# Half of the gathered-key products summed by ScalarE instead of VectorE

## The chip, the cores and the metric

The kernel runs on one core of a Trainium2 chip. The metric is the device time of one execution in microseconds (us); for several runs the median is given.

## The reference, cut to what matters

The program is one step of a decoder layer with two kinds of tokens: 1024 prompt tokens and 8 x 8 sample tokens. The change touches the sample tokens' sparse attention alone. An indexer chooses 256 keys for each sample token, the keys are gathered from a paged cache, and each of the 4 heads needs its dot product with the query:

```python
_, idx = lax.top_k(score, top_k)                       # 256 of 8200 keys for each sample token
k_sel, v_sel = gather_kv(idx)                          # rows of 4 heads x 128
logits = jnp.einsum('bthd,btkhd->bthk', q, k_sel) * (DH_B ** -0.5) + bias
```

So there are 64 tokens x 256 keys x 4 heads of dot products over 128 numbers. The layer's other branch (a short convolution, SiLU and a normalisation of its q and k, all on prompt tokens) and the merge gates (a projection and a sigmoid) are worked out in the same stretch of the program.

## The kernel before, in words

The program is split into phases with a barrier at the end of each. The first phase, which ends at line 1081, is the one that matters; its end (`end_phase`) lets no engine go on before all are done. The order of work on each engine is written out by hand: each engine runs its own instruction list from top to bottom, and semaphores tie the lists together. The last part of the first phase, from about 945 us of the span to its end, has these lists:

- **GpSimd (POOL), `gather_rows`, lines 330 to 355.** The 64 x 256 keys come in 16 groups of 8 slots; a slot is 128 gathered rows of 512 numbers, one for each partition, so a group is 128 x 8 x 512. Two buffers KG[0] and KG[1] take the even and the odd groups. For group k the queue waits until group k-2, which lay in the same buffer, has been used up (line 345), copies the indices (lines 341 and 347), starts a broadcast load of four query rows (line 455), and issues eight indirect DMAs (line 352).
- **VectorE (DVE), lines 1064 to 1078.** For group k `key_products(k)` waits for the queries and the keys, and runs 32 fused instructions (line 1040), one for each slot and head: 128 columns multiplied by the query and summed into one column of `lgs`. The last of them releases the buffer (s_kgu). Between the groups stand the pieces of the other branch: `normalise(n)` (line 1058) behind groups 2, 3, 4, 5, 7, 8, 9 and 10 for n = 0 to 7, and `conv(n)` (lines 1049 to 1054) behind group n-2 for n = 2 and 3, n-1 for n = 4 to 7, and n for n = 8 to 11.
- **TensorE (PE), lines 627 to 630.** Gate chunks 6 to 15 (line 600), each into one of two PSUM buffers, so that chunk g waits for the output of chunk g-2; behind chunks 7 to 14 stand the sums for the normalisation (line 623).
- **ScalarE (ACT), lines 742 to 751.** For each gate chunk g from 6 to 15: `gate_out(g)`, which takes the chunk out of PSUM through a sigmoid (lines 359 and 361); for g from 7 to 14 `root(g-7)` (a logarithm and an exponential, lines 738 and 740), which `normalise` waits for; and then the SiLUs that SILU_AFTER lists under g (line 727, with a square at line 734 for n under 8). `silu(n)` waits for `conv(n)`. Sigmoid, SiLU, and logarithm with exponential need different tables, so there are table loads between them.
- **SyncE (SP), lines 408 to 427.** Stores the gate chunks, loads the convolution's inputs, and stores its outputs.

```python
SILU_AFTER = {6: (2,), 7: (3,), 9: (4,), 10: (5,), 11: (6,), 12: (7,), 14: (8,), 15: (9, 10, 11)}
def conv_at(n):
    return n - 2 if n < 4 else n - 1 if n < 8 else n
```

Of the kernel before, what the change touches and what calls it, by code (L numbers as in the profile page):

```python
# [17 lines left out]
ALU = mybir.AluOpType  # L18
ACT = mybir.ActivationFunctionType
# [7 lines left out]
H, DH = 4, 128  # L27
# [20 lines left out]
A_CH = 3 * H  # L48
# [78 lines left out]
def program(nc, a, o, s):  # L127

    with ExitStack() as ctx:
# [19 lines left out]
        def sems(name, n):  # L149
            return [sem(f"{name}{k}") for k in range(n)]  # L150
# [19 lines left out]
        def take(n):  # L170
            top[0] += n
            return top[0] - n
# [23 lines left out]
        lgs = at(take(512), 512)  # L196
# [68 lines left out]
        KG = [at(z + 4096, 4096).rearrange("p (n d) -> p n d", d=512), at(kg2, 4096).rearrange("p (n d) -> p n d", d=512)]  # L265
        QBC = [at(pg + b * 2048, 2048) for b in range(2)]
        QKS = at(take(512), 512).rearrange("p (c t) -> p c t", t=NS)
        ISC = [at(take(8), 8, I32) for b in range(2)]
        PDM = at(take(4), 4)
# [21 lines left out]
        s_seek, s_cnt, s_low, s_flip = sem("candidates"), sem("candidates_counted"), sem("candidate_too_high"), sem("bits_to_flip")  # L291
        s_thr, s_side = sem("thresholds"), sem("sides")
        s_kgi, s_kgm, s_kgu = sems("keys_in", 2), sems("keys_times_queries", 2), sems("keys_summed", 2)
        N_SEEK = BITS + 1
        s_qbc = sems("queries_in", 2)
        s_ci, s_cv, s_cva, s_cvo = sems("conv_in", 3), sem("conv_done"), sem("conv_silu"), sems("conv_stored", 4)
# [3 lines left out]
        GATES_FIRST = 6  # L300
        NORMED = 2 * H

        ROOT_AFTER = 7
        SILU_AFTER = {6: (2,), 7: (3,), 9: (4,), 10: (5,), 11: (6,), 12: (7,), 14: (8,), 15: (9, 10, 11)}
        LOAD_AFTER = {5: (0, 1, 2, 3, 4), 6: (5,), 7: (6,), 9: (7,), 10: (8,), 11: (9, 10), 13: (11,)}
        STORE_AFTER = {8: (0,), 9: (1,), 10: (2, 3), 12: (4,), 13: (5,), 14: (6, 8), 15: (7, 9, 10, 11)}
        assert sorted(sum(SILU_AFTER.values(), ())) == list(range(2, A_CH))
        assert sorted(sum(LOAD_AFTER.values(), ())) == sorted(sum(STORE_AFTER.values(), ())) == list(range(A_CH))
        N_OUT = 4 * N_A + NT + 1 + 2

# [16 lines left out]
            def settle(self):  # L327
                self.eng.wait_ge(self.s, self.n)

        def gather_rows(pool, own, ring, cache, s_in, s_u, isc, pdm, beside=None):  # L330

            own(pool.memset(pdm, 0.0))  # L334
            for b in range(2):
                own(pool.memset(ring[b], 0.0))
            n0 = own.n

            def carry(k):
                pool.wait_ge(own_g, i * 6 + (n0 + k))  # L340
                pool.tensor_tensor(pdm[:, 2:4], pdm[:, 0:2], pdm[:, 0:2], ALU.add).then_inc(own_g, 1)

            with pool.Fori(0, 8) as i:
                for b in range(2):
                    pool.wait_ge(s_u[b], i)
                    carry(3 * b)
                    pool.tensor_copy(isc[b], idx_cache[:, bass.ds(i * 16 + 8 * b, 8)]).then_inc(own_g, 1)
                    carry(3 * b + 2)
                    if beside:
                        beside(i, b)  # L350
                    for n in range(8):
                        pool.indirect_dma_start(out=ring[b][:, n, :], out_offset=None, in_=a[cache],  # L352
                                                in_offset=bass.IndirectOffsetOnAxis(ap=isc[b][:, n:n + 1], axis=0),
                                                bounds_check=CK_ROWS - 1, oob_is_err=False).then_inc(s_in[b], 16)
            own.n = n0 + 48
# [13 lines left out]
        with nc.Block() as block:  # L369
# [66 lines left out]
            @block.gpsimd  # L436
            def _(pool):
                own = Own(pool, own_g)
                pool.dma_start(PTI, a["PTI"]).then_inc(s_pt, 16)

                pool.wait_ge(s_pix, 1)
                for j in range(8):
                    for g in range(4):
                        if j:
                            pool.wait_ge(s_ktp, 2 * (4 * (j - 1) + g) + 2)
                        n = g * 8 + j
                        pool.indirect_dma_start(
                            out=PG[g].rearrange("p o n -> p (o n)"), out_offset=None, in_=a["CI"],
                            in_offset=bass.IndirectOffsetOnAxis(ap=PIX[:, n:n + 1], axis=0),
                            bounds_check=CI_ROWS - 1, oob_is_err=False).then_inc(s_pg[g], 16)  # L450

                pool.wait_ge(s_idx, 1)

                def load_queries(i, b):
                    pool.dma_start(QBC[b], s["QS"][bass.ds(i * 8 + 4 * b, 4), :].rearrange("q n -> (q n)")
                                   .partition_broadcast(P)).then_inc(s_qbc[b], 16)
                pool.wait_ge(s_qso, 32)
                gather_rows(pool, own, KG, "CK", s_kgi, s_kgu, ISC, PDM, load_queries)
                counts["pool"] = own.n

            @block.tensor
# [171 lines left out]
            def _(act):  # L633
                own = Own(act, own_a)
# [12 lines left out]
                for c in range(5):  # L647
                    b = (c + 1) % 2
# [52 lines left out]
                def gate_out(g):  # L701
                    act.wait_ge(s_sto[g % 4], 16 * (N_A + g // 4))
                    act.wait_ge(s_gp, g + 1)
                    thirds_out(act, STG[g % 4], g % 2, ACT.Sigmoid).then_inc(s_gat, 1)
# [8 lines left out]
                n = 0  # L713
                for step in range(N_SEEK):
                    count(step)
                    for n in range(out_by(step), out_by(step + 1)):
                        projection_out(n)
                for n in range(out_by(N_SEEK), N_OUT):
                    projection_out(n)
                act.wait_ge(s_thr, 1)  # L720
                for i in TILES:
                    act.activation(SCP[i], SCP[i], ACT.Sign, scale=-1.0, bias=CAND[:, i:i + 1],
                                   accum_out=CNT[:, i:i + 1]).then_inc(s_side, 1)

                def silu(n):
                    act.wait_ge(s_cv, n + 2)
                    act.activation(CV[n % 4], CV[n % 4], ACT.Silu).then_inc(s_cva, 1)
                    if n < NORMED:
                        if n >= 4:
                            act.wait_ge(s_qkn, n - 3)  # L730
                        if n == 3:
                            act.wait_ge(s_qso, 32)
                        act.wait_ge(s_cva, n + 1)
                        act.activation(SQ[n % 4], CV[n % 4], ACT.Square).then_inc(s_sqa, 1)

                def root(n):
# [2 lines left out]
                    act.wait_ge(s_nrt, n + 1)  # L739
                    act.activation(SQ[n % 4], SQ[n % 4], ACT.Exp, scale=-0.5).then_inc(s_nme, 1)  # L740

                for g in range(GATES_FIRST):
                    gate_out(g)
                silu(0)
                silu(1)
                for g in range(GATES_FIRST, 16):
                    gate_out(g)
                    if 0 <= g - ROOT_AFTER < NORMED:
                        root(g - ROOT_AFTER)
                    for n in SILU_AFTER.get(g, ()):  # L750
                        silu(n)
                counts["act"] = own.n

            @block.vector
            def _(dve):
                own = Own(dve, own_v)
# [6 lines left out]
                for j in range(8):  # L763
                    last = dve.tensor_scalar(PIX.rearrange("p (g j) -> p g j", j=8)[:, :, j], PIF, float(j), None, ALU.add)
# [16 lines left out]
                for h in range(HI):  # L781
                    src = QI[DI * (h % 2):DI * (h % 2) + DI, h // 2, SEQ:T].rearrange("p (b t) -> p b t", t=DEC_T)
                    for par in range(2):
                        c0 = par * NS + h * DEC_T
                        last = dve.tensor_copy(QB[par * DI:par * DI + DI, :, c0:c0 + DEC_T], src)
# [7 lines left out]
                for par in range(2):  # L793
                    last = dve.tensor_tensor(WLT[0:NS, par * NS:(par + 1) * NS].rearrange("p (h t) -> p h t", t=DEC_T),
                                             ws[0:NS, NT, :].unsqueeze(2).to_broadcast([NS, HI, DEC_T]),
                                             C("BEQ", NS)[:, 64:128].rearrange("p (h t) -> p h t", t=DEC_T), ALU.mult)
# [7 lines left out]
                for b in range(DEC_B):  # L804
                    last = dve.tensor_scalar(CM[:, b, :], CM[:, b, :], WCOL[:, b:b + 1], None, ALU.mult)
# [147 lines left out]
                for b in range(3):  # L953
                    last = dve.memset(CI[b][:, 0:3], 0.0)
# [77 lines left out]
                def key_products(kg):  # L1032
                    i, b = kg // 2, kg % 2
                    dve.wait_ge(s_qbc[b], i * 16 + 16)
                    dve.wait_ge(s_kgi[b], i * P + P)
                    for n in range(8):
                        for h in range(H):
                            head = KG[b][:, n, h * DH:(h + 1) * DH]
                            at_col = i * 64 + 32 * b + 4 * n + h
                            last = dve.tensor_tensor_reduce(head, head, QBC[b][:, n // 2 * 512 + h * DH:n // 2 * 512 + (h + 1) * DH], 1.0, 0.0,  # L1040
                                                            ALU.mult, ALU.add, lgs[:, at_col:at_col + 1])
                    last.then_inc(s_kgu[b], 1)
# [32 lines left out]
                dve.wait_ge(s_qkn, NORMED)  # L1075
                for b in range(2):
                    dve.wait_ge(s_kgu[b], 8)
                own.settle()
                counts["dve"] = own.n

# [45 lines left out]
        s_qkv, s_in = sems("tile_pair_in", 4), sem("tile_pairs_in")  # L1126
# [1526 lines left out]
```

## Time and profile before

| what | value |
|---|---|
| median of 3 runs | 2981.34 us (2981.24 to 2982.09) |
| the profiled execution's own time | 2983.22 us |
| its span in the trace | 2981.5 us |
| busy shares of the whole span | PE 84%, DVE 58%, ACT 32%, POOL 20% |
| first gather of keys issued | 955.44 us |
| last key product starts | 1182.0 us |

The span is cut into stretches when it is read: shares over the whole span say little about the stretch from 955 to 1182 us, in which the gathered keys are used. In a timeline row the first number is the start in us from the span's start, the second the duration in us; the bracket at its end is the idle time ahead of it on its engine and what ended it. In a row that groups instructions, the numbers behind the bar are the busy us, the mean ns of one, and the idle us before them with what ended it.

### The profile page before, as it was taken

How to read it: one execution, taken by the hardware profiler on the slowest of the kernel's cores; microseconds unless marked ns; L12 is line 12 of the kernel's file. 1: busy time of each engine (PE TensorE's matmuls, PEld its weight loads, DVE VectorE, ACT ScalarE, POOL GpSimd, SP SyncE). 2: the span in 40 equal slices, each digit the busy share in tenths (PEclk: the TensorE clock that was granted, in tenths of full speed). 3: DMA queues.
4: the chain of work that ended last, by engine and by line, in shares of the span. 5: the costliest groups of instructions: out<-in, count | busy, mean ns of one | idle time of the engine just before them, and what ended most of it. 6: DMA issues, size and time to landing. Idle time of an engine off the chain costs nothing. (4 is left out here: it accounts for less than half of the span.)

```text
span 2981.5 us, 39739 instructions
## 1 busy us (share of the span) xinstructions
PE 2500.8 (84%) x15070; PEld 2009.9 (67%) x15070; DVE 1717.7 (58%) x2962; ACT 956.6 (32%) x1507; POOL 609.4 (20%) x618
## 2 busy tenths in 40 slices
PE   6989999999678980788784488899699999969997
PEld 3744466665245550688772356899599999969996
DVE  1032799999998786545545346543554445534444
ACT  2022644444431551222204234121322223214443
POOL 0011000000002775232233476211000000002221
PEclk9889999999889995799855689899799999989998
DMA  4033011111113987200003765330211111133111
GB/s 179 4 120 106 1 59 66 66 66 58 68 56 135 320 328 243 96 0 0 4 1 127 238 183 143 140 154 1 70 65 65 65 65 65 65 124 147 39 39 60
DMA packets 75306, 285.10 MB, mean 96 GB/s; under 512 B 11376, under 2 KB 18032, under 8 KB 68944
## 3 DMA queue, kind: packets, MB, share of 16 engines
q1 hardware_dynamic: 44176, 168.80, 15.4%
q0 software_dynamic: 30752, 113.65, 11.7%
q8 instruction: 56, 0.92, 0.1%
q10 hardware_dynamic: 288, 1.44, 0.1%
q14 instruction: 34, 0.28, 0.0%
HBM read 228.48 MB, written 55.44 MB: 95 GB/s over the span
## 5 line engine op out<-in xcount | busy, mean ns | idle before, releaser
L2304 PE MATMUL psum<-up_parts 128*128 128x272 f32 x4224 | 530.1, 288 | 27.9 <-DVE up_parts L2359 27.9
L2304 PEld LDWEIGHTS psum<-up_parts 128*128 128x128 f32 x4224 | 529.9, 188 | 28.7 <-issue 28.7
L473 PE MATMUL psum<-base,rest 128*128 128x364 f32 (+1 forms) x1392 | 429.8, 470 | 18.0 <-DVE base L770 14.0
L473 PEld LDWEIGHTS psum<-base,rest 128*128 128x128 f32 x1392 | 265.2, 191 | 182.4 <-issue 22.1
L2476 PE MATMUL psum<-down_parts 128*128 128x272 f32 x2112 | 272.7, 291 | 33.5 <-DVE down_parts L2529 26.7
L2476 PEld LDWEIGHTS psum<-down_parts 128*128 128x128 f32 x2112 | 269.4, 189 | 36.8 <-DVE down_parts L2529 27.2
L600 PE MATMUL psum<-base,rest 128*128 128x364 f32 (+1 forms) x768 | 241.1, 474 | 17.9 <-ACT rest L691 13.0
L709 ACT ACTIVATE rest<-rest 128x384 bf16<-128x384 f32 (+2 forms) x192 | 184.3, 963 | 162.2 <-DVE rest L881 159.8
L600 PEld LDWEIGHTS psum<-base,rest 128*128 128x128 f32 x768 | 147.5, 192 | 111.7 <-ACT rest L691 13.4
L2131 PE MATMUL psum<-merge_parts 128*128 128x272 f32 x1536 | 198.0, 292 | 19.9 <-POOL merge_parts L2124 13.9
L2131 PEld LDWEIGHTS psum<-merge_parts 128*128 128x128 f32 x1536 | 197.6, 192 | 20.3 <-POOL merge_parts L2124 14.1
L2529 DVE TENSOR_TENSOR down_parts<-down,down_parts 128x1088 fp32r<-128x1088 f32 x88 | 114.2, 1299 | 157.8 <-ACT down_parts L2494 157.8
L2324 ACT ACTIVATE up<-psum 128x816 f32<-128x816 f32 x44 | 37.5, 853 | 384.4 <-PE psum L2304 384.4
L2389 DVE TENSOR_SCALAR up<-up 128x16 f32 (+1 forms) x44 | 7.7, 176 | 255.3 <-ACT up L2326 255.3
L856 DVE MAX8 rest<-rest 128x8 f32<-128x4160 f32 x32 | 143.8, 4495 | 5.9 <-issue 5.8
L352 POOL DMA_INDIRECT rest<-in_CK,rest x128 | 137.5, 1074 | 39.0 <-issue 38.1
L1040 DVE CUSTOM_DVE_ANT_0 rest<-rest 128x128 f32<-128x128 f32 x512 | 111.9, 287 | 55.6 <-DMA rest<-in_CK,rest 55.6
L352 POOL DMA_INDIRECT rest<-in_CV,rest x128 | 134.7, 1052 | 43.6 <-issue 42.2
L859 DVE FIND_INDEX8 rest<-rest 128x8 uint32<-128x4160 f32 x32 | 143.5, 4486 | 0.0
L860 DVE MATCH_REPLACE8 rest<-rest 128x4160 f32<-128x4160 f32 x32 | 143.2, 4476 | 0.0
L334 POOL MEMSET rest<- 128x4 f32 x2 | 0.7, 369 | 667.4 <-DVE base L1029 650.6
L2398 DVE SCALAR_TENSOR_TENSOR up<-up,base 128x1104 f32<-128x1104 f32 x88 | 120.5, 1369 | 12.0 <-DVE up L2398 1.5
(399 smaller groups left out, 3706.6 us busy)
## 6 DMA issues: line engine op xcount, KB each, us to landing
rest<-in_WG SPq DMA_DIRECT2D x11, 2048.0 KB, 8.9
up<-in_WUP SPq DMA_DIRECT2D x44, 512.0 KB, 4.5
tmp_PR<-rest SPq DMA_DIRECT2D x40, 544.0 KB, 2.7
rest<-tmp_QS POOLq DMA_DIRECT2D x16, 1024.0 KB, 7.1
tmp_H<-base POOLq DMA_DIRECT2D x22, 544.0 KB, 4.8
down<-in_WDN SPq DMA_DIRECT2D x8, 1408.0 KB, 5.9
merge<-tmp_PR SPq DMA_DIRECT2D x16, 544.0 KB, 4.7
rest<-tmp_PR SPq DMA_DIRECT2D x12, 512.0 KB, 5.6
```

The lines of the kernel that those rows point to most:

```text
L352: pool.indirect_dma_start(out=ring[b][:, n, :], out_offset=None, in_=a[cache], in_offset=bass.IndirectOffsetOnAxis(ap=isc[b][:, n:n + 1], ...
L473: last = pe.matmul(PP[b][:, c0:c0 + n], weights(k), rhs(k)[:, t0:t0 + n], start=(k == 0), stop=(k == K - 1))
L600: last = pe.matmul(PP[g % 2][:, c0:c0 + n], WB[w][:, k, c * P:(c + 1) * P], XN[:, k, t0:t0 + n], start=(k == 0), stop=(k == KD - 1))
L709: last = act.activation(SEEN[i], SCP[i], ACT.Sign, scale=SIGN[:, i:i + 1], bias=CAND[:, i:i + 1], accum_out=CNT[:, i:i + 1])
L856: own(dve.max(M8, SC))
L859: own(dve.max_index(MI8, M8, SC))
L860: own(dve.match_replace(SC, M8, SC, MARK))
L2131: last = pe.matmul(PB[m][:, c0:c0 + TG], weights(wp), inputs(ip)[:, t0:t0 + TG], start=(k == 0 and n == 0), stop=(k == K - 1 and n == 2))
L2304: last = pe.matmul(PB[m][:, c0:c0 + TG], WUP[wp][b][:, k, m * P:(m + 1) * P], XP[xp][:, k, t0:t0 + TG], start=(k == 0 and n == 0), stop=(k ...
L2398: ins = dve.scalar_tensor_tensor(out=out, in0=pad[:, j:j + OUTW], scalar=w, in1=out, op0=ALU.mult, op1=ALU.add)
L2476: last = pe.matmul(PB[m][:, c0:c0 + TG], WDP[wp][b][:, m * P:(m + 1) * P], HP[hp][b][:, t0:t0 + TG], start=(k == 0 and n == 0), stop=(k == ...
L2529: dve.tensor_tensor(HP[1][b], HH[:, k, :], HP[0][b], ALU.subtract).then_inc(s_hl[b], 1)
```

## The change

Of the eight slots of a group, VectorE multiplies the even four with plain instructions over 512 columns (all four heads at once, in place), and raises a new count (s_kgm). ScalarE, in a new function `key_sums(kg)`, waits for that count and sums the products with 16 copies, one for each slot and head, 128 columns each, in place, with the accumulator output going to the column of `lgs`; the last raises another new count (s_kga). The odd four slots stay on VectorE's fused instruction. GpSimd now waits for both releases of a buffer before it gathers into it again, and VectorE waits for both at the end of the phase.

On ScalarE's list `key_sums(0)` to `key_sums(8)` stand ahead of `gate_out(7)` to `gate_out(15)`. `key_sums(9)` follows `silu(9)` and `silu(10)`, `silu(11)` is moved behind it, and `key_sums(10)` to `key_sums(15)` end the list.

```diff
-        SILU_AFTER = {6: (2,), 7: (3,), 9: (4,), 10: (5,), 11: (6,), 12: (7,), 14: (8,), 15: (9, 10, 11)}
+        SILU_AFTER = {6: (2,), 7: (3,), 9: (4,), 10: (5,), 11: (6,), 12: (7,), 14: (8,), 15: (9, 10)}
...
                 for b in range(2):
                     pool.wait_ge(s_u[b], i)
+                    if s_u2:
+                        pool.wait_ge(s_u2[b], i)
...
+                def key_sums(kg):
+                    i, b = kg // 2, kg % 2
+                    act.wait_ge(s_kgm[b], i + 1)
+                    for n in range(0, 8, 2):
+                        for h in range(H):
+                            head = KG[b][:, n, h * DH:(h + 1) * DH]
+                            at_col = i * 64 + 32 * b + 4 * n + h
+                            last = act.activation(head, head, ACT.Copy, accum_out=lgs[:, at_col:at_col + 1])
+                    last.then_inc(s_kga[b], 1)
...
                 for g in range(GATES_FIRST, 16):
+                    if g > GATES_FIRST:
+                        key_sums(g - GATES_FIRST - 1)
                     gate_out(g)
                     if 0 <= g - ROOT_AFTER < NORMED:
                         root(g - ROOT_AFTER)
                     for n in SILU_AFTER.get(g, ()):
                         silu(n)
+                key_sums(9)
+                silu(11)
+                for kg in range(10, 16):
+                    key_sums(kg)
...
                     dve.wait_ge(s_kgi[b], i * P + P)
-                    for n in range(8):
+                    for n in range(0, 8, 2):
+                        q = QBC[b][:, n // 2 * 512:(n // 2 + 1) * 512]
+                        last = dve.tensor_tensor(KG[b][:, n, :], KG[b][:, n, :], q, ALU.mult)
+                    last.then_inc(s_kgm[b], 1)
+                    for n in range(1, 8, 2):
                         for h in range(H):
...
                 for b in range(2):
                     dve.wait_ge(s_kgu[b], 8)
+                    dve.wait_ge(s_kga[b], 8)
```

## Rows read from the trace of the kernel before

**Rows 1.** Busy time by stretch, 958 to 1183 us: PE, PEld, DVE, ACT, POOL, clock, DMA.

```profile
958.00:1183.00 225.00, 149.93 (x478) 90.05 (x476) 167.97 (x1082) 90.85 (x88) 166.13 (x187) 0.85 0.86 302
```

**Rows 2.** Groups of instructions by line, 958 to 1184 us: key products, POOL's carry, SiLU, normalisation.

```profile
L1040 DVE CUSTOM_DVE_ANT_0 rest<-rest 128x128 f32<-128x128 f32 x512 | 111.9, 287 | 55.6 <-DMA rest<-in_CK,rest 55.6
...
L341 POOL TENSOR_TENSOR rest<-rest 128x2 f32<-128x2 f32 x30 | 20.0, 665 | 7.0 <-DVE base L1040 5.2
...
L727 ACT ACTIVATE rest<-rest 128x1024 f32<-128x1024 f32 x11 | 11.6, 1057 | 57.7 <-DVE rest L1054 57.7
...
L1058 DVE TENSOR_TENSOR rest<-rest 128x1024 f32<-128x1024 f32 x8 | 9.7, 1215 | 0.0
```

**Rows 3.** Timeline of POOL: first instruction of groups 2, 7, 10, 14 and 15.

```profile
978.67 0.46 POOL L341 TENSOR_TENSOR rest<-rest 128x2 f32<-128x2 f32 x1 [0.66 <-DVE base L1040]
...
1050.24 1.15 POOL L341 TENSOR_TENSOR rest<-rest 128x2 f32<-128x2 f32 x1
...
1091.80 0.93 POOL L341 TENSOR_TENSOR rest<-rest 128x2 f32<-128x2 f32 x1 [0.87 <-DVE base L1040]
...
1148.42 0.20 POOL L341 TENSOR_TENSOR rest<-rest 128x2 f32<-128x2 f32 x1
...
1160.52 0.21 POOL L341 TENSOR_TENSOR rest<-rest 128x2 f32<-128x2 f32 x1
```

**Rows 4.** Timeline of DVE: conv 2, then first products of groups 1, 7, 10, 15.

```profile
978.34 0.74 DVE L1049 TENSOR_SCALAR rest<-rest,base 128x1024 f32<-128x1024 f32 x1
...
983.19 0.29 DVE L1040 CUSTOM_DVE_ANT_0 rest<-rest 128x128 f32<-128x128 f32 x1
...
1067.67 0.29 DVE L1040 CUSTOM_DVE_ANT_0 rest<-rest 128x128 f32<-128x128 f32 x1 [0.57 <-DMA rest<-in_CK,rest]
...
1112.32 0.29 DVE L1040 CUSTOM_DVE_ANT_0 rest<-rest 128x128 f32<-128x128 f32 x1 [1.85 <-DMA rest<-in_CK,rest]
...
1175.45 0.29 DVE L1040 CUSTOM_DVE_ANT_0 rest<-rest 128x128 f32<-128x128 f32 x1 [5.03 <-DMA rest<-in_CK,rest]
```

**Rows 5.** Line 1040 by itself: ns min/median/max, first and last start in us.

```profile
L1040 DVE CUSTOM_DVE_ANT_0 rest<-rest x512: 276/283/358, 971.4 to 1182.0; 128x128 f32<-128x128 f32 x171
```

**Rows 6.** Timeline of ACT: silu 2, gate 7, root 0, silu 3.

```profile
983.28 1.06 ACT L727 ACTIVATE rest<-rest 128x1024 f32<-128x1024 f32 x1 [17.28 <-DVE rest L1054]
...
985.44 1.28 ACT L359 ACT_TABLE_LOAD   x1
...
987.90 1.28 ACT L738 ACT_TABLE_LOAD   x1
...
992.70 1.28 ACT L727 ACT_TABLE_LOAD   x1
995.16 1.06 ACT L727 ACTIVATE rest<-rest 128x1024 f32<-128x1024 f32 x1 [1.18 <-DVE rest L1054]
```

**Rows 7.** Timeline of PE: the sums behind gate chunk 7.

```profile
976.69 1.88 PE L623 MATMUL psum<-rest,base 128*128 128x512 f32 x4
```

**Rows 8.** Groups of instructions by shape, whole span: the nearest relatives of the new ones.

```profile
L1611 DVE TENSOR_TENSOR rest<-rest 128x512 f32<-128x512 f32 x8 | 5.5, 685 | 0.0
...
L1464 ACT ACTIVATE rest<-rest 128x512 f32 x8 | 5.0, 621 | 2.8 <-PE psum L1382 1.6 <-DVE rest L1580 1.2
...
L1464 ACT ACTIVATE rest<-rest 128x256 f32<-128x256 f32 x1 | 0.4, 417 | 1.1 <-DVE rest L1676 1.1
...
L1933 ACT ACTIVATE rest<-rest 128x128 f32<-128x128 f32 x4 | 1.6, 401 | 4.1 <-DVE rest L2022 4.0
```

**Rows 9.** Timeline of ACT: an accumulating activation and the read behind it.

```profile
404.28 0.71 ACT L709 ACTIVATE rest<-rest 128x384 bf16<-128x384 f32 x1
404.88 0.20 ACT L709 ACTIVATION_READ_ACCUMULATOR rest<-rest 128x1 f32 x1
```

**Rows 10.** Timeline of ACT: an exponential, then a plain copy.

```profile
1204.04 0.63 ACT L1459 ACTIVATE rest<-rest 128x512 f32<-128x512 f32 x1
1205.90 0.63 ACT L1464 ACTIVATE rest<-rest 128x512 f32 x1 [1.24 <-DVE rest L1580]
```

More of the change, by code:

```diff
@@ L293, in program @@
         s_kgi, s_kgm, s_kgu = sems("keys_in", 2), sems("keys_times_queries", 2), sems("keys_summed", 2)
+        s_kga = sems("keys_summed_by_act", 2)
         N_SEEK = BITS + 1
@@ L303, in program @@
         ROOT_AFTER = 7
-        SILU_AFTER = {6: (2,), 7: (3,), 9: (4,), 10: (5,), 11: (6,), 12: (7,), 14: (8,), 15: (9, 10, 11)}
+        SILU_AFTER = {6: (2,), 7: (3,), 9: (4,), 10: (5,), 11: (6,), 12: (7,), 14: (8,), 15: (9, 10)}
         LOAD_AFTER = {5: (0, 1, 2, 3, 4), 6: (5,), 7: (6,), 9: (7,), 10: (8,), 11: (9, 10), 13: (11,)}
         STORE_AFTER = {8: (0,), 9: (1,), 10: (2, 3), 12: (4,), 13: (5,), 14: (6, 8), 15: (7, 9, 10, 11)}
-        assert sorted(sum(SILU_AFTER.values(), ())) == list(range(2, A_CH))
+        assert sorted(sum(SILU_AFTER.values(), ())) == list(range(2, A_CH - 1))
         assert sorted(sum(LOAD_AFTER.values(), ())) == sorted(sum(STORE_AFTER.values(), ())) == list(range(A_CH))
@@ L328, in settle, with gather_rows @@
                 self.eng.wait_ge(self.s, self.n)
-        def gather_rows(pool, own, ring, cache, s_in, s_u, isc, pdm, beside=None):
+        def gather_rows(pool, own, ring, cache, s_in, s_u, isc, pdm, beside=None, s_u2=None):
             own(pool.memset(pdm, 0.0))
@@ L457, in _ @@
                 pool.wait_ge(s_qso, 32)
-                gather_rows(pool, own, KG, "CK", s_kgi, s_kgu, ISC, PDM, load_queries)
+                gather_rows(pool, own, KG, "CK", s_kgi, s_kgu, ISC, PDM, load_queries, s_kga)
                 counts["pool"] = own.n
```

## The prediction

> **What bounds the kernel now.** I read the busy time of the stretch first, then the groups of instructions in it, then the timelines of the engines side by side. From 958 to 1183 us, 225 us, VectorE is the busiest engine with 168 us, GpSimd is close with 166, ScalarE has 91 [rows 1]. But busiest is not binding: ahead of its key products VectorE sat idle for 55.6 us until a gather had landed [rows 2]. POOL's timeline says why: without other work beside it a group takes 12.1 us to issue (1148.42 to 1160.52) [rows 3], and the first product follows the group's release by 14.9 us (1160.52 to 1175.45) [rows 3, 4]. The gathers pace the stretch; VectorE hangs behind them. GpSimd hardly waits for a buffer: 5.2 us in all for line 1040 [rows 2], 0.66 and 0.87 of them at groups 2 and 10 [rows 3]. The last product starts at 1182.0 [rows 5]; the phase's barrier follows it.
>
> The row to keep in mind is ScalarE's. Gate chunk 7 was complete in PSUM by 976.7, since PE was then at the sums behind it [rows 7], yet ScalarE began its output only at 985.44. In between it stood idle 17.28 us for `silu(2)`, which waited for `conv(2)` on VectorE [rows 6]. So a ready instruction on ScalarE's list doesn't pass a waiting one. In all, ScalarE waits 57.7 us ahead of its SiLUs for a convolution [rows 2]. Today that is harmless: POOL doesn't wait for ScalarE.
>
> **The change, part by part.** Prices first.
>
> *VectorE.* A group takes 6.9 us (971.4 to 978.34) [rows 4, 5], 0.217 us for each of 32. After: 16 fused, 3.5 us, and 4 products of 512 columns. The nearest such instruction lasts 0.685 us [rows 8], about 0.60 from start to start if some 0.08 overlaps; I take 2.4 us and keep 2.8 as the upper end. Together 5.9: 1.0 us less a group.
>
> *ScalarE.* No 128-column copy with an accumulator is in the trace. Copies of 512 and 256 columns last 0.621 and 0.417 us [rows 8], so 128 gives some 0.315. An accumulating activation overlaps its read by 0.11 us (404.28 + 0.71 against 404.88), and the read, 0.20 us long, adds 0.09 if it is overlapped likewise [rows 9]: 0.30 us a pair, 4.8 us for 16. Lower end: the read costs nothing, 3.3 us. Upper end: the 0.401 us of the 128-column form that is on record [rows 8], which gives 0.38 a pair and 6.1 us. The copy needs no table load of its own: after an exponential it ran without one [rows 10].
>
> On ScalarE's price a page speaks against the move. The Trainium skill (ScalarE: Activation LUTs, Rules for kernel authors) gives plain elementwise arithmetic to VectorE; its What ACT_TABLE_LOAD costs puts an activation without pointer operands at 186 ns plus 0.833 ns a column with 93 ns overlapped, an estimate of 0.20 us for 128 columns and 3.2 us a group, with no price for the read. By that the sum below would be 9 x 1.6 = 14 us smaller.
>
> *The waits.* They decide. POOL may issue group k+2 only after `key_sums(k)`, for which ScalarE must get past everything listed ahead of it: `gate_out(k+6)`, `root(k-1)` and, for k = 3, 4, 5, 6 and 8, a SiLU whose convolution VectorE runs *behind* key products k. `key_sums(9)` and `key_sums(10)` stand behind `silu(10)` and `silu(11)`, whose convolutions come after products 10 and 11: POOL can't issue group 11 until group 10 has landed and been worked off, nor group 12 until group 11 has. There the two buffers are worth one. Behind POOL's new wait, its query loads and eight gathers are queued, and VectorE waits for those.
>
> Links: convolution 4.9 us (978.34 to 983.19) [rows 4]; normalisation 1.1 (1.215 [rows 2] less overlap); SiLU with square 2.2 (983.28 to 985.44), alone 1.1; gate output 2.5 with its table load (to 987.90); root 4.8 (to 992.70) [rows 6]. A SiLU's own 1.28 us load is hidden where ScalarE comes early: at `silu(3)` it ran ahead of the wait [rows 6]. Release to first product: 17.4 us in the middle, where convolutions run beside POOL (1050.24 to 1067.67); ends 14.9 and 20.5 (1091.80 to 1112.32) [rows 3, 4]. From group 11 on, with VectorE idle, 14.9.
>
> The chain, as times of the trace of before:
> - Group 2: `silu(2)` ends at 985.4 - 1.0, plus 4.8 = 989.2; before, 978.7.
> - Group 3: + 2.5 + 4.8 + 3.4 (`silu(3)`, load exposed) + 4.8 = 1004.7.
> - Group 5: + 17.4 + 5.9 + 1.1 + 4.9 + 2.2 + 4.8 = 36.3, so 1041.0.
> - Group 7: again 36.3, 1077.3; before, 1050.2.
> - Group 8: through gate 12, root 5, `silu(7)`, `key_sums(6)`, + 15.5 = 1092.8.
> - Group 10: + 17.4 + 5.9 + 1.1 + 4.9 + 1.1 + 4.8 = 35.2, 1128.0; before, 1091.8.
> - Group 11: another 35.2 by the forward wait, 1163.2.
> - Group 12: + 14.9 + 5.9 + 4.9 + 1.1 + 4.8 = 31.6, 1194.8.
> - Group 15: three more groups at 12.1, 1231.1.
> - End: + 14.9 + 2.4 + 4.8 = 1253.2; the last sums end after VectorE's last product (+ 5.9).
>
> Before, the last product ended at 1182.0 + 0.3 = 1182.3. The stretch gets **71 us longer**. Behind the barrier nothing changes. The gates end later too (`gate_out(15)` waits for `key_sums(8)`, at 1128), and so do the stores behind them, but both lie well ahead of 1253 and cost nothing; if the gather chain were gone, the gates would cost some 20 us beyond their end before, still inside 1182.
>
> The profiled execution took 2983.2 us, 1.7 more than its span and 1.9 more than the median. With 71 it is 3054; against the median of 2981.3 it is 3052.
>
> Bounds: nine `key_sums` lie on the chain, -13 to +12; nine products, up to +3; four middle links, -10 to +12. Ends 48 and 98: 3029 to 3079.
>
> **The rivals.**
>
> *VectorE is the bound and is relieved.* It is the busiest [rows 1], ScalarE has room, and 16 x 1.0 us go: 2965. It needs `key_sums(k)` to be done by the time POOL has issued group k+1: products of k start 14.9 - 12.1 = 2.8 us after that group begins, plus 2.4 + 4.8 makes 10.0 of 12.1. It decides at 2.1 us: if ScalarE comes later than that, POOL waits. Against it: a convolution and a SiLU alone, 6.0 us, exceed it, and so does a root with a gate output (7.3). For it: the 57.7 us of waits might lie where no sums stand behind them. 3%. The Trainium skill (Perfetto Trace Analysis, Identifying the Most-Contended Engine) would name VectorE by occupancy and have it relieved first; the 55.6 us of idle time ahead of its products speak against that here.
>
> *The pace of POOL hides everything.* VectorE's microsecond goes into a longer wait for the gather, and only POOL's few short waits go: within 0.2% (6 us, about what a measurement of this kernel can tell from no change). It needs the same 2.1 us. 3%.
>
> *Only the forward waits bite.* Up to group 10 nothing is lost (1091.8). Then products 10 start at 1112.3 and with 5.9 + 1.1 + 4.9 + 1.1 + 4.8 release group 11 at 1130.1; group 12 at 1161.7, group 15 at 1198.0, end at 1220.1: 38 us, 3019. For it: the gate queue could keep up if the middle links run at 14.9 and the sums at 3.3. Against it: `silu(2)` alone holds POOL back 10 us at group 2. 9%.
>
> *The sums cost more than bounded*, for instance a table load of 1.28 us at each of the nine links: + 12 beyond the middle, 3064, inside the range. This is counted with the forecast, 85% together.
>
> **How the numbers follow.** The likeliest is the chain: 3052. Its own ends are 3029 and 3079; ends all pointing one way are unlikely, but a chain of waits more often finds one more than one fewer, so I go to 3082 above and stay at 3030 below, leaving out the smaller cases. Faster by over 0.2%: 3%. Within 0.2%: 3%. Slower by over 0.2%: 94%.
>
> **What would show it.** Right: POOL's waits ahead of line 341, 5.2 us in all before [rows 2], become some 60 to 90 us, released by ScalarE's sums; the two longest, about 20 us each, at groups 11 and 12; ScalarE's longest waits stay at the SiLUs; VectorE's idle time ahead of its products more than doubles; the next phase starts near 1255. Sums at 0.30 us a pair, products at 0.60. Wrong: POOL's wait rows stay short, or its groups keep to 14 us apart while gates and SiLUs run late; or the new rows are far from those prices.

## The result, and the profile after

The changed kernel takes 3054.67 us (median of 4 runs, 3049.69 to 3056.09) against 2981.29 us (2978.31 to 2982.09). The ratio is 1.0245, with a 95% interval of 1.0227 to 1.0263: 73 us slower. The profiled execution took 3049.69 us with a span of 3048.0; it is the lowest of the four times, 5 us under the median.

The busy time of the stretch that answers to [rows 1], now from 958 to 1255 us:

```profile
958.00:1255.00 297.00, 152.07 (x483) 90.62 (x481) 151.47 (x636) 166.75 (x600) 159.72 (x188) 0.77 0.67 230
```

VectorE lost 16.5 us of work (168 to 151), ScalarE gained 76 (91 to 167), and the stretch grew from 225 to 297 us. No engine is busy for more than 167 of its 297 us: the time went into waiting. The groups of instructions of the changed kernel from 940 to 1270 us, a little more than the stretch, where line 342 is the old line 341, 1057 and 1063 the products, 752 the sums, and 730 the SiLU:

```profile
L752 ACT ACTIVATE rest<-rest 128x128 f32<-128x128 f32 x256 | 74.9, 293 | 37.4 <-DVE rest L1057 37.4
L1063 DVE CUSTOM_DVE_ANT_0 rest<-rest 128x128 f32<-128x128 f32 x256 | 56.0, 286 | 0.0
L752 ACT ACTIVATION_READ_ACCUMULATOR rest<-rest 128x1 f32 x256 | 47.7, 186 | 0.0
...
L1057 DVE TENSOR_TENSOR rest<-rest 128x512 f32<-128x512 f32 x64 | 40.0, 688 | 141.7 <-DMA rest<-in_CK,rest 141.7
...
L730 ACT ACTIVATE rest<-rest 128x1024 f32<-128x1024 f32 x12 | 12.7, 1057 | 106.8 <-DVE rest L1077 106.8
...
L342 POOL TENSOR_TENSOR rest<-rest 128x2 f32<-128x2 f32 x32 | 11.1, 346 | 82.3 <-ACT rest L752 80.7
```

The last row is the new wait: GpSimd stands idle 80.7 us until ScalarE's sums release a buffer, where it waited 5.2 us for VectorE before [rows 2]. That idle time comes back as VectorE's wait for a gather, 141.7 us in place of 55.6, and ScalarE itself waits 106.8 us for convolutions, because VectorE gets its keys late. GpSimd's timeline (start, duration, idle time ahead and its releaser), at the first instruction of groups 2, 3, 5, 7, 8, 10, 11, 12 and 15:

```profile
989.96 0.68 POOL L342 TENSOR_TENSOR rest<-rest 128x2 f32<-128x2 f32 x1 [10.47 <-ACT rest L752]
...
1005.31 0.19 POOL L342 TENSOR_TENSOR rest<-rest 128x2 f32<-128x2 f32 x1 [2.02 <-ACT rest L752]
...
1040.98 0.92 POOL L342 TENSOR_TENSOR rest<-rest 128x2 f32<-128x2 f32 x1 [9.11 <-ACT rest L752]
...
1077.68 0.25 POOL L342 TENSOR_TENSOR rest<-rest 128x2 f32<-128x2 f32 x1 [7.79 <-ACT rest L752]
...
1093.21 0.19 POOL L342 TENSOR_TENSOR rest<-rest 128x2 f32<-128x2 f32 x1 [3.12 <-ACT rest L752]
...
1127.94 0.21 POOL L342 TENSOR_TENSOR rest<-rest 128x2 f32<-128x2 f32 x1 [6.73 <-ACT rest L752]
...
1162.16 0.19 POOL L342 TENSOR_TENSOR rest<-rest 128x2 f32<-128x2 f32 x1 [20.50 <-ACT rest L752]
...
1193.89 0.18 POOL L342 TENSOR_TENSOR rest<-rest 128x2 f32<-128x2 f32 x1 [19.65 <-ACT rest L752]
...
1231.47 0.21 POOL L342 TENSOR_TENSOR rest<-rest 128x2 f32<-128x2 f32 x1
```

The two waits of 20 us, at groups 11 and 12, are those where ScalarE's list has it wait for a later group before it releases an earlier one. ScalarE's timeline shows what it stood at: `silu(8)`, the gate output that `key_sums(8)` held up, and then `silu(10)` and `silu(11)`. Each of these two waits for a convolution behind the products of the group that GpSimd issued last, and GpSimd can't issue the next group until it is past:

```profile
1121.89 1.06 ACT L730 ACTIVATE rest<-rest 128x1024 f32<-128x1024 f32 x1 [8.53 <-DVE rest L1077]
...
1127.64 1.28 ACT L362 ACT_TABLE_LOAD   x1
...
1156.21 1.06 ACT L730 ACTIVATE rest<-rest 128x1024 f32<-128x1024 f32 x1 [19.35 <-DVE rest L1077]
...
1187.85 1.06 ACT L730 ACTIVATE rest<-rest 128x1024 f32<-128x1024 f32 x1 [25.91 <-DVE rest L1077]
```

VectorE's timeline ends the stretch. The first row is the start of the next phase in the kernel before, the others the products of the last group and the start of the next phase in the changed kernel:

```profile
1184.68 0.20 DVE L1546 TENSOR_TENSOR rest<-base 128x36 f32<-128x36 f32 x1 [2.35 <-PEq L146]
...
1246.77 2.50 DVE L1057 TENSOR_TENSOR rest<-rest 128x512 f32<-128x512 f32 x4 [6.66 <-DMA rest<-in_CK,rest]
...
1256.23 0.20 DVE L1570 TENSOR_TENSOR rest<-base 128x36 f32<-128x36 f32 x1 [3.56 <-PEq L146]
```

### The profile page after: what moved, and what is told of

It reads as the page before. It is cut to its first block and busy times, and to the rows that moved or that the text cites. A ratio compares the mean times of both kernels' runs of the same rounds, so it can differ in the third digit from the quotient of the medians.

```text
span 3048.0 us, 39820 instructions
## 1 busy us (share of the span) xinstructions
PE 2502.0 (82%) x15070; PEld 2007.3 (66%) x15070; DVE 1701.1 (56%) x2514; ACT 1031.8 (34%) x2019; POOL 601.0 (20%) x618
## 5 line engine op out<-in xcount | busy, mean ns | idle before, releaser
L603 PEld LDWEIGHTS psum<-base,rest 128*128 128x128 f32 x768 | 147.6, 192 | 111.9 <-ACT rest L694 13.4
```

The source lines that it names most:

```text
L603: last = pe.matmul(PP[g % 2][:, c0:c0 + n], WB[w][:, k, c * P:(c + 1) * P], XN[:, k, t0:t0 + n], start=(k == 0), stop=(k == KD - 1))
```

## The experiments

The theory was that the place of the sums in ScalarE's list holds the gathers back. The rivals were that the moved work costs by its size, that only the two forward waits cost, and that VectorE is the bound after all. Each run is measured against the kernel before on its own chip, at 2981 to 2982 us. The edits are abridged, and their lines in part condensed. Where sums or products are left out, VectorE also sets `lgs` to zero once, early in the phase.

**wait_only.** The wait without the work.

```diff
 def key_sums(kg):
-    act.wait_ge(s_kgm[b], i + 1)
-    ... 16 copies with accumulators
+    act.wait_ge(s_kgu[b], i + 1)
+    act.activation(KG[b][:, 0, 0:8], KG[b][:, 0, 0:8], ACT.Copy).then_inc(s_kga[b], 1)
...
-    for n in range(0, 8, 2): dve.tensor_tensor(...)
-    for n in range(1, 8, 2):
+    for n in range(8):
```

> Only the new wait is added: VectorE keeps all 32 fused products of a group, and at each place of the sums ScalarE runs one copy of 8 columns once the group's products are done, and releases the buffer. Nothing of the computation is left out. Theory (the place in ScalarE's list holds the gathers back): the same chain with 6.9 us for products and 0.2 for a release: group 10 released at 1107.6, group 11 at 1139.2, group 12 at 1167.2, the stretch ends at 1225, 43 us later than before: 3024 us, between 3018 and 3030. Rival (the moved work costs by its size on ScalarE): with no work moved, 2981 to 2986. Rival (only the two forward waits bite): 3011.

Measured: 3037.81 us, ratio 1.0186 (1.0169 to 1.0203), 56 us over before and outside the range expected. No work was moved and three quarters of the loss is there: the size of the work is not its main part. The 56 us are somewhat too much for the wait alone, since VectorE keeps 6.9 us of products a group here, where the changed kernel has 5.9. GpSimd's waits at groups 4, 6, 8, 11 and 12 of this kernel (line 748 is the release):

```profile
1015.86 0.63 POOL L342 TENSOR_TENSOR rest<-rest 128x2 f32<-128x2 f32 x1 [5.22 <-ACT rest L748]
...
1050.59 0.18 POOL L342 TENSOR_TENSOR rest<-rest 128x2 f32<-128x2 f32 x1 [6.62 <-ACT rest L748]
...
1083.23 0.18 POOL L342 TENSOR_TENSOR rest<-rest 128x2 f32<-128x2 f32 x1 [6.70 <-ACT rest L748]
...
1146.58 0.19 POOL L342 TENSOR_TENSOR rest<-rest 128x2 f32<-128x2 f32 x1 [19.22 <-ACT rest L748]
1174.62 0.18 POOL L342 TENSOR_TENSOR rest<-rest 128x2 f32<-128x2 f32 x1 [16.01 <-ACT rest L748]
```

What I missed is the second chain, that of the even groups (4, 6, 8; the prediction followed 3, 5 and 7). The expected 1107.6 for group 10 puts group 8 at 1076. It came at 1083.2, which is 32.6 us after group 6: 17.4 + 6.9 + 4.9 + 2.2 + 0.2 is 31.6. With full sums on ScalarE's list the two chains ran level, as ScalarE reached `silu(7)` without a wait; with short ones the even groups' was the longer, and ScalarE waited there for the convolution. `silu(7)` in the changed kernel, and then in wait_only:

```profile
1086.01 1.06 ACT L730 ACTIVATE rest<-rest 128x1024 f32<-128x1024 f32 x1
...
1080.61 1.06 ACT L730 ACTIVATE rest<-rest 128x1024 f32<-128x1024 f32 x1 [8.88 <-DVE rest L1068]
```

The stretch grew by 51 us in place of 43; the other 5 us of the median lie in later phases, which vary by some us from one execution to the next (the matmuls of the up projection, which no variant touches, were busy for 530.1 us in the profile of before and 533.7 here).

**short_sums.** The order and all waits, one sixteenth of the sums.

```diff
-    for n in range(0, 8, 2):
-        for h in range(H):
+    for n in range(6, 8, 2):
+        for h in range(H - 1, H):
             last = act.activation(head, head, ACT.Copy, accum_out=...)
```

> As the changed kernel, but ScalarE sums one head of the sixteen in each group (0.3 us in place of 4.76); the other fifteen sums are left out and their logits stay zero. Waits and order are unchanged. Theory: eight of the sums on the chain lose 4.5 us each, a little of it taken back by POOL's own 12.4 us a group, and the last loses 1.3 until VectorE's fused products are last: 35 us less than the changed kernel, 3020 us, between 3014 and 3025. Rival (the size of the work on ScalarE is the cost): back to 2981 to 2986. Rival (only forward waits): two links of 4.5 and the end, 3044.

Measured: 3027.93 us, ratio 1.0154 (1.0137 to 1.0171): 27 us of the 73 go with the length of the sums, 46 stay with an almost empty `key_sums`. The time is 8 us over the expectation and outside its range. The even groups' chain is there too, at groups 6 and 8 (31.5 us apart):

```profile
1049.10 0.61 POOL L342 TENSOR_TENSOR rest<-rest 128x2 f32<-128x2 f32 x1 [4.82 <-ACT rest L752]
...
1080.61 0.24 POOL L342 TENSOR_TENSOR rest<-rest 128x2 f32<-128x2 f32 x1 [4.82 <-ACT rest L752]
```

**forward_waits.** Only the two places changed in which ScalarE waits for a later group.

```diff
-SILU_AFTER = {... 15: (9, 10)}
+SILU_AFTER = {... 15: (9,)}
...
 key_sums(9)
+silu(10)
+key_sums(10)
 silu(11)
-for kg in range(10, 16):
+for kg in range(11, 16):
```

> As the changed kernel, but the sums of groups 9 and 10 stand ahead of the SiLUs 10 and 11 on ScalarE's list, so that neither waits for products of a later group. Theory: group 11 is released at about 1142 and group 12 at 1162, the stretch ends at about 1221 in place of 1254: 33 us less than the changed kernel, 3021 us, between 3016 and 3027. Rival (only the two forward waits bite): everything is given back, 2981 to 2987. Rival (the size of the moved work): no change, 3050 to 3056.

Measured: 3021.64 us, ratio 1.0135 (1.0118 to 1.0152): 33 us come back, as worked out, and 40 stay, so the two forward waits are a good part and not the whole. Groups 10, 12 and 13 of this kernel; group 11 has no wait, and the two 20 us waits have become 0 and 6.73:

```profile
1123.91 0.27 POOL L342 TENSOR_TENSOR rest<-rest 128x2 f32<-128x2 f32 x1 [6.73 <-ACT rest L752]
...
1158.53 0.28 POOL L342 TENSOR_TENSOR rest<-rest 128x2 f32<-128x2 f32 x1 [6.73 <-ACT rest L752]
1172.30 0.19 POOL L342 TENSOR_TENSOR rest<-rest 128x2 f32<-128x2 f32 x1 [1.41 <-ACT rest L752]
```

**by_due_time.** The same instructions, ScalarE's list in another order.

```diff
-for g in range(GATES_FIRST, 16):
-    if g > GATES_FIRST: key_sums(g - GATES_FIRST - 1)
-    gate_out(g); root(g - ROOT_AFTER); silu(n) for n in SILU_AFTER[g]
-key_sums(9); silu(11); key_sums(10) ... key_sums(15)
+ORDER = ((6, 0, None), (7, None, 2), (None, 1, None), (8, None, 3), (None, 2, None), (9, None, None),
+         (None, 3, 4), (10, None, None), (None, 4, 5), (11, None, None), (None, 5, 6), (12, 6, 7), (13, 7, None),
+         (None, 8, 8), (14, None, None), (None, 9, 9), (15, None, None), (None, 10, 10), (None, 11, 11),
+         (None, 12, None), (None, 13, None), (None, 14, None), (None, 15, None))
+for g, kg, n in ORDER: gate_out(g) and root, then key_sums(kg), then silu(n)
```

> As the changed kernel in every instruction, but ScalarE's list is put into the order in which its entries came due in the trace of the kernel before: each group's sums stand ahead of the SiLU whose convolution follows that group's products, and gate outputs go between. Theory: POOL hardly waits for ScalarE, groups keep to 13 to 14 us, the stretch ends within a few us of 1182: 2975 to 2988 us, no measurable difference from before. Rival (the size of the work on ScalarE, 16 x 4.76 us, is the cost): 3030 to 3055. Rival (VectorE is the bound, and only the waits hid it): 2965.

Measured: 2994.04 us, ratio 1.0039 (1.0025 to 1.0053). Order alone gives back 61 of the 73 us, with every multiplication and sum still where the change put it. So the size of the work isn't the main cost. But 12 us are left, more than the range expected, and this run doesn't say why.

**vector_part** and **half_products.** What a relief of VectorE is worth by itself.

```diff
 # vector_part, against the kernel before
-for n in range(8):
+for n in range(0, 8, 2): dve.tensor_tensor(KG[b][:, n, :], KG[b][:, n, :], q, ALU.mult)
+for n in range(1, 8, 2):
     for h in range(H): dve.tensor_tensor_reduce(...)
 # half_products, against the kernel before
-for n in range(8):
+for n in range(1, 8, 2):
     for h in range(H): dve.tensor_tensor_reduce(...)
```

> VectorE's part of the change alone: it multiplies the even slots in 512 columns and fuses the odd ones (5.9 us a group in place of 6.9), ScalarE sums nothing and GpSimd waits for VectorE alone, as before. The sums of the even slots are left out, their logits stay zero. Theory (the gathers pace the stretch, VectorE hangs behind them): the last group ends 1.0 us sooner and GpSimd's short waits shrink: 2975 to 2981 us, within 0.2% of before. Rival (VectorE is the bound): 16 x 1.0 us less, 2965.

> The kernel before with the products of the even slots left out: VectorE has 16 fused instructions a group, 3.5 us in place of 6.9, and nothing else changes. Theory: the last group ends 3.4 us sooner and GpSimd's 5.2 us of waits mostly go: 2970 to 2978 us, which is then the most that any relief of VectorE here can bring. Rival (VectorE is the bound): 16 x 3.4 us less, 2926.

Measured: vector_part 2983.66 us, ratio 1.0005 (0.9996 to 1.0014), no difference, though 3 us above the range expected; half_products 2968.83 us, ratio 0.9959 (0.9947 to 0.9972). Half of VectorE's products, 55 us of its busy time (111.9 to 56.5), are worth 12 us when they cost nothing anywhere, 1 us beyond the range expected. Most of the rest turns into a longer wait for the gathers, as the products' rows of half_products show against [rows 2]: 89.6 us of idle time in place of 55.6.

```profile
L1041 DVE CUSTOM_DVE_ANT_0 rest<-rest 128x128 f32<-128x128 f32 x256 | 56.5, 287 | 89.6 <-DMA rest<-in_CK,rest 89.6
```

So VectorE's part of the change gains nothing measurable, even where ScalarE has nothing to do for it. (In vector_part the gathers' instructions also took 6 us more in all, see the last section; what the relief would bring without that was not measured.)

**sums_first.** To find the last 12 us, the sums moved further ahead. The edit is against by_due_time.

```diff
-         ... (9, None, None), (None, 3, 4), (10, None, None), (None, 4, 5), (11, None, None), (None, 5, 6), ...
+         ... (None, 3, None), (9, 4, 4), (10, 5, 5), (11, 6, 6), (12, 7, 7), (13, 8, None), (14, 9, 8), (None, None, 9),
+         (None, 10, None), (15, 11, 10), (None, 12, 11), ...
```

> As by_due_time in every instruction, with the sums of groups 3 to 11 moved further up ScalarE's list: those of group 3 ahead of gate 9, and each later one one gate earlier than there, so that the gates and their roots, 7.3 us each, wait for the sums and not the other way round. Theory (what was left of the cost in by_due_time, 12 us, is the place in the list: GpSimd still waited 16.3 us for the sums): GpSimd's waits for the sums fall below 8 us and the time to 2980 to 2989. Rival (what was left is the price of the moved work, in ScalarE's time or in slower gathers beside it): no change, 2992 to 2997.

Measured: 2994.15 us, ratio 1.0044 (1.0029 to 1.0060), and GpSimd's waits 16.5 us as in by_due_time (16.3): my expectation fell, the rival's held. These waits (us in all, times, longest) in by_due_time and in sums_first:

```profile
POOL rest L342 <- ACT rest L752: 16.3, 6, 5.5
...
POOL rest L342 <- ACT rest L752: 16.5, 8, 5.5
```

The busy time between the sums of group 5 and those of group 8 (PE, PEld, DVE, ACT, POOL) has the reason. The first row is the same stretch of the kernel before, the second sums_first:

```profile
1051.00:1097.00 46.00, 46.00 (x147) 27.61 (x146) 35.43 (x207) 25.15 (x26) 35.80 (x41) 1.00 0.83 296
...
1051.00:1097.00 46.00, 46.00 (x144) 27.31 (x143) 31.39 (x122) 45.37 (x127) 31.01 (x35) 0.98 0.86 307
```

TensorE is busy throughout in both, so it doesn't tell them apart. ScalarE is busy for 45.37 of 46 us (25.15 before). It is full. Its round of sums, gate, root and SiLU took 15.4 us, and as every group needs one such round, the groups came 15.3 to 15.6 us apart there (groups 6 to 10). Four table loads of 1.28 us are part of each round, one each for sigmoid, logarithm, exponential and SiLU. An order with fewer of them was not tried, so it isn't shown that no order would be free of loss.

**two_slots.** The same list with half the sums.

```diff
-for n in range(0, 8, 2):   # multiplied apart and summed by ScalarE
+for n in (0, 4):
-for n in range(1, 8, 2):   # fused on VectorE
+for n in (1, 2, 3, 5, 6, 7):
```

> As sums_first, but two slots of a group go to ScalarE in place of four (8 sums, 2.4 us) and six stay fused on VectorE (about 6.4 us a group). Theory (in sums_first ScalarE itself was full: from the sums of group 5 to those of group 8 it came round every 15.4 us without idle time, 4.8 for the sums, 2.5 for the gate, 4.8 for the root, 3.4 for the SiLU, while the gathers alone go at 13 to 14): its round falls to 13.1 us, GpSimd's waits for the sums from 16.5 to under 8 us and the time to 2980 to 2988. Rival (the 12 us left are slower gathers beside the 512-column products, or the order): 2991 to 2997.

Measured: 2980.57 us, ratio 0.9995 (0.9984 to 1.0006). The 12 us are gone, and with them GpSimd's waits at the release for the sums; what is left, 6.4 us, is for VectorE as before. This run also halves the products of 512 columns, but these by themselves don't cost the 12 us: vector_part has all of them and no sums, at 1.0005. GpSimd's waits, and ScalarE in the same 46 us:

```profile
POOL rest L342 <- DVE base L1063: 6.4, 3, 5.1
...
1051.00:1097.00 46.00, 46.00 (x147) 27.58 (x146) 36.94 (x173) 39.90 (x81) 35.10 (x44) 1.00 0.92 338
```

Not tried: letting GpSimd gather again before ScalarE has summed, with the products in a buffer of their own. That takes 4096 columns of on-chip memory, and the kernel's allocation for the phase has 63 of its 53000 left. No version that does the whole computation beat the kernel before by more than its interval.

## Why the prediction was right

*The sum.* 3052 was forecast and 3054.67 measured, and the chain holds at every step. Forecast and traced release, in us: group 2 at 989.2 and 989.96, group 3 at 1004.7 and 1005.31, group 5 at 1041.0 and 1040.98, group 7 at 1077.3 and 1077.68, group 8 at 1092.8 and 1093.21, group 10 at 1128.0 and 1127.94, group 11 at 1163.2 and 1162.16, group 12 at 1194.8 and 1193.89, group 15 at 1231.1 and 1231.47. The absolute times flatter the forecast a little, since in this profile the first group of gathers began 1.28 us later than in that of before (954.02 against 952.74). From one of these releases to the next the largest error is 1.3 us, so no large errors cancel. The last sums ended at 1254.1 for 1253.2. The next phase began 71.5 us later (1256.23 against 1184.68), for 71 forecast. In the profile the whole execution grew by 66 us only, since its later phases were 5 us shorter in all than in the profile of before; the medians are 73 apart. The mechanism and the size are right; that the two medians agree within 3 us is partly luck, as the four times spread over 6 us.

*The prices.* The pair of copy and read was put at 0.30 us from start to start: it took 0.29, and sixteen with the way to the next instruction 4.8 us (1122.86 to 1127.64 for group 8), with the copy 293 ns and the read 186. The page's formula (the Trainium skill, ScalarE: Activation LUTs, What ACT_TABLE_LOAD costs) gives 293 ns for the copy, and the trace agrees; what it doesn't price, the read, adds some 0.1 us to the pair (0.29 against 0.20), and that is why the sum by that formula alone would have been 14 us too small. The products of 512 columns took 688 ns, four of them 2.5 us for 2.4. There was no table load at the copies, so "The sums cost more than bounded" has fallen too.

*The waits.* GpSimd's waits for the sums came to 80.7 us (60 to 90 forecast), the longest 20.5 and 19.7 at groups 11 and 12, ScalarE's longest at the SiLUs. `gate_out(15)` began at 1127.64 for 1128 and cost nothing, as the stretch ran on to 1254.

*The rivals.* "VectorE is the bound" has fallen: vector_part, 1.0005. The rule of the Trainium skill to relieve the engine with the highest occupancy first (Perfetto Trace Analysis, Identifying the Most-Contended Engine) doesn't lead to the bound in this stretch: VectorE was at 75% busy, the most, and halving its products brought 12 us, 0.4% of the execution. "Only the forward waits" has fallen: forward_waits kept 40 of 73 us. "The pace of POOL hides everything" has fallen with the result itself, 73 us slower.

*What the prediction misread.* Two small slips change nothing in the result. Of the 17.28 us that ScalarE stood idle for `silu(2)`, only 6.6 lie behind 976.69, where gate chunk 7 was complete; the rest came earlier. And nine products at up to 0.4 us more are 3.6 us, not 3.

*What the prediction lacked.* Two things that its sum didn't need. The even groups have a chain of their own, which is as long as the one I followed and takes over once the sums get shorter; so wait_only and short_sums came 8 to 14 us above their expectations. And ScalarE's room was judged by 91 busy us of 225. In the part with gates it has less: 25 of 46 us were busy there before, and the sums of the groups fill the rest, so that neither of the two best orders tried was free of loss.

## What to carry to other kernels

Before work is moved to an idle engine, follow the release of its buffer: an engine with time to spare releases late all the same if the releasing instruction stands in its list behind waits for something further down the same chain, and with two buffers one such forward wait makes them one. Ask first whether the relieved engine is what others wait for; the row to read is its idle time and what ended it, not its busy share. And where room is sought on an engine, take its busy time in the part where the work will land, and compare the length of one round there with the pace of the queue that it feeds.

## What the hardware showed beside this

In vector_part the gathers' own instructions on GpSimd took 1122 ns on average, against 1074 before and 1068 in half_products, although VectorE had less to do a group than before:

```profile
L352 POOL DMA_INDIRECT rest<-in_CK,rest x128 | 143.6, 1122 | 39.0 <-issue 37.2 <-DVE base L1044 1.8
```

Over 128 of them that is 6 us. Set against VectorE's timeline, the 39 gathers that ran beside a product of 512 columns took 1193 ns on average (up to 1558), while the 49 that ran beside neither such a product nor an instruction of 1024 columns took 1006. Before, the 77 that ran beside the fused products of 128 columns alone took 1012. Instructions of 1024 columns go with slow gathers in both kernels: 1196 ns here and 1280 before. So the wide products go with the slower gathers; why is open, as no run here varied their width alone, and the kernel's time didn't show it.
